# Counting passes of a top-k search: VectorE's share in two halves, one compared plainly and its marks added in the accumulating operation

### What is the reference?

```python
def prompt_attention(q, k, v, iq, iw, ik):          # 32 blocks of 128 queries
    n_sel = min(TOPK_MAX, t // 4)                   # 256
    scores = indexer_scores(iqb, iwb, ik)           # sum_h w * relu(q_idx . k_idx)
    scores = jnp.where(key_pos <= qpos, scores, -jnp.inf)
    _, idx = lax.top_k(scores, n_sel)
    valid = idx <= qpos
    return selected_attention(qb, gather_rows(k, idx), gather_rows(v, idx), valid)
```

### What was edited?

VectorE's part of a pass becomes two instructions on half of its keys each. The first is a plain `tensor_scalar` compare that writes marks (0 or 1, bf16). The second is a `scalar_tensor_tensor` that compares the other half, adds the marks of the first, and accumulates the sum. Between them VectorE does at most one block of attention logits. For the high-half passes the first half's int16 values are copied once per tile, contiguous, into `packed`. The rates in the planning code follow (`per_key`), a pass has a greater fixed cost there, and ScalarE's share is held between 0.25 and 0.55 where it was 0.125 to 0.875. To make room, the tie scan keeps two chunks of 1024 and the `excess` step follows each chunk, where it took 2048 keys after all scans; ScalarE's junk output is narrower.

```diff
-        key = ...; junk = sb("at_junk", [P, SEQ], mybir.dt.int8); ... runs = sb("at_runs", [P, SEQ], BF16); ...
+        key = ...; junk = sb("at_junk", [P, SEQ * 9 // 16], mybir.dt.int8); ... runs = sb("at_runs", [P, 2, 1024], BF16);
+        hits = sb("at_hits", [P, SEQ * 3 // 8], BF16); packed = sb("at_packed", [P, SEQ * 3 // 8], mybir.dt.int16); ...
+        per_key = lambda i: 0.65e-3 if i < 16 else 0.78e-3
-            pieces = [... for x in [("scan", x) for x in parts(t, 1024)] + [("excess", x) for x in parts(t, 2048)] + [("join", 0)]]
+            pieces = [... for x in [(what, x) for x in parts(t, 1024) for what in ("scan", "excess")] + [("join", 0)]]
-            v += 0.2 * len(passes)
+            v += 0.35 * len(passes)
-            counts = sum(L(t) for t, i in shared) * VECTOR * SCALAR / (VECTOR + SCALAR)
+            counts = sum(L(t) * per_key(i) * SCALAR / (per_key(i) + SCALAR) for t, i in shared)
-                share = (ahead / len(shared) + VECTOR * N) / (VECTOR + SCALAR) / N
-                n_act = 32 * round(N / 32 * min(max(share, 0.125), 0.875))
+                share = (ahead / len(shared) + per_key(i) * N) / (per_key(i) + SCALAR) / N
+                n_act = 16 * round(N / 16 * min(max(share, 0.25), 0.55))
...
-                def count(t, i, src, value, n):
+                def compare(t, i, src, value, n):
                     e.wait_ge(sem("thr", t), event(t, n))
+                    half_ = splits[t, i] // 2
+                    ch.ready()
+                    ch.then(e.tensor_scalar(hit(t, i), src[:, 0:half_], value, None, ALU.is_ge))
+
+                def count(t, i, src, value):
                     ch.ready()
                     wait(e, sem("found", t), found(t, i))
-                    e.tensor_scalar(junk[:, used(t, 0, N)], src[:, 0:N], value, None, ALU.is_ge, ALU.add, accum_out=cD[:, x:x + 1]).then_inc(sem("found", t), 1)
+                    half_, x = splits[t, i] // 2, side(t)
+                    e.scalar_tensor_tensor(hit(t, i), src[:, half_:2 * half_], value, hit(t, i), ALU.is_ge, ALU.add, accum_out=cD[:, x:x + 1]).then_inc(sem("found", t), 1)
...
+                            widest = max(splits[t, k] for k in range(16)) // 2
+                            ch.then(e.tensor_copy(first_half[:, 0:widest], src[:, 0:widest]))
+                        compare(t, i, first_half, value, n)
...
-                    for t, what, i in pieces:
-                        find(t, what, i)
-                        for one in left[:per]:
-                            read_logits(*one)
+                    for one in pieces:
+                        begin(*one)
+                        for logits in left[:1]:
+                            read_logits(*logits)
+                        finish(*one)
+                        for logits in left[1:per]:
+                            read_logits(*logits)
```

More of the change, by code:

```diff
@@ L662, in phase_attend @@
         r = sb("at_relu", [P, 3, 2, CUT])
-        key = sb("at_key", [P, 2, SEQ]); junk = sb("at_junk", [P, SEQ], mybir.dt.int8); mark = sb("at_mark", [P, SEQ], BF16); runs = sb("at_runs", [P, SEQ], BF16); drop = sb("at_drop", [P, 2, SEQ], BF16)
+        key = sb("at_key", [P, 2, SEQ]); junk = sb("at_junk", [P, SEQ * 9 // 16], mybir.dt.int8); mark = sb("at_mark", [P, SEQ], BF16); runs = sb("at_runs", [P, 2, 1024], BF16);
+        hits = sb("at_hits", [P, SEQ * 3 // 8], BF16); packed = sb("at_packed", [P, SEQ * 3 // 8], mybir.dt.int16); drop = sb("at_drop", [P, 2, SEQ], BF16)
         flips = sb("at_flips", [P, CUT], I32); causal = sb("at_causal", [P, P]); early = sb("at_early", [P, 3 * P], BF16)
@@ L745, in phase_attend @@
                     due(base + 4, "mask", (t, what, 0))
-            pieces = [(t, *x) for t in group_of(k - 2) for x in [("scan", x) for x in parts(t, 1024)] + [("excess", x) for x in parts(t, 2048)] + [("join", 0)]]
+            pieces = [(t, *x) for t in group_of(k - 2) for x in [(what, x) for x in parts(t, 1024) for what in ("scan", "excess")] + [("join", 0)]]
             for n, x in enumerate(pieces):
@@ L796, in phase_attend @@
                     continue
-                share = (ahead / len(shared) + VECTOR * N) / (VECTOR + SCALAR) / N
-                n_act = 32 * round(N / 32 * min(max(share, 0.125), 0.875))
+                share = (ahead / len(shared) + per_key(i) * N) / (per_key(i) + SCALAR) / N
+                n_act = 16 * round(N / 16 * min(max(share, 0.25), 0.55))
                 splits[t, i] = N - n_act
-            ahead = max(min(ahead + sum(VECTOR * splits[x] - SCALAR * (L(x[0]) - splits[x]) for x in shared), 4.0), -4.0)
+            ahead = max(min(ahead + sum(per_key(x[1]) * splits[x] - SCALAR * (L(x[0]) - splits[x]) for x in shared), 4.0), -4.0)
         with nc.Block() as block:
@@ L905, in count @@
                     at, x = slice(splits[t, i], L(t)), side(t)
-                    e.activation(junk[:, used(t, at.start, at.stop)], src[:, at], ACT.Sign, bias=bias, scale=-1.0, accum_out=cA[:, x:x + 1]).then_inc(sem("cnt", t), 1)
+                    e.activation(junk[:, first(t) * 9 // 16:first(t) * 9 // 16 + L(t) - splits[t, i]], src[:, at], ACT.Sign, bias=bias, scale=-1.0, accum_out=cA[:, x:x + 1]).then_inc(sem("cnt", t), 1)
                 def find(t, what, i):
@@ L1103, in fresh_keys, with hit, values, begin @@
                     ch.then(e.tensor_tensor(raw, raw, flips[:, 0:w], ALU.bitwise_xor))
-                def count(t, i, src, value, n):
+                def hit(t, i):
+                    at = first(t) * 3 // 8
+                    return hits[:, at:at + splits[t, i] // 2]
+                def compare(t, i, src, value, n):
                     e.wait_ge(sem("thr", t), event(t, n))
+                    half_ = splits[t, i] // 2
+                    ch.ready()
+                    ch.then(e.tensor_scalar(hit(t, i), src[:, 0:half_], value, None, ALU.is_ge))
+                def count(t, i, src, value):
                     ch.ready()
                     wait(e, sem("found", t), found(t, i))
-                    N, x = splits[t, i], side(t)
-                    e.tensor_scalar(junk[:, used(t, 0, N)], src[:, 0:N], value, None, ALU.is_ge, ALU.add, accum_out=cD[:, x:x + 1]).then_inc(sem("found", t), 1)
-                def find(t, what, i):
+                    half_, x = splits[t, i] // 2, side(t)
+                    e.scalar_tensor_tensor(hit(t, i), src[:, half_:2 * half_], value, hit(t, i), ALU.is_ge, ALU.add, accum_out=cD[:, x:x + 1]).then_inc(sem("found", t), 1)
+                def values(t, i):
+                    keys, x = key[:, half(t), used(t, 0, L(t))], slice(side(t), side(t) + 1)
+                    if i < 16:
+                        return keys.bitcast(I16).rearrange("p (n k) -> p n k", k=2)[:, :, 1], packed[:, first(t) * 3 // 8:], thr[:, x], i + 1
+                    return keys, keys, thr[:, x] if i < 32 else thr1[:, x], i + 2
+                def begin(t, what, i):
                     N, x = L(t), slice(side(t), side(t) + 1)
                     keys = key[:, half(t), used(t, 0, N)]
-                    high = keys.bitcast(I16).rearrange("p (n k) -> p n k", k=2)[:, :, 1]
                     low = keys.bitcast(U16).rearrange("p (n k) -> p n k", k=2)[:, :, 0]
-                    if what == "pass" and i < 16:
+                    if what == "pass":
+                        src, first_half, value, n = values(t, i)
                         if i == 0:
@@ L1127, in find @@
                             e.memset(thr[:, x], -0.5).then_inc(sem("thr", t), 1)
-                        count(t, i, high, thr[:, x], i + 1)
-                    elif what == "pass":
-                        count(t, i, keys, thr[:, x] if i < 32 else thr1[:, x], i + 2)
+                            widest = max(splits[t, k] for k in range(16)) // 2
+                            ch.then(e.tensor_copy(first_half[:, 0:widest], src[:, 0:widest]))
+                        compare(t, i, first_half, value, n)
                     elif what == "build":
@@ L1136, in find, with finish @@
                         e.scalar_tensor_tensor(keys, mark[:, used(t, 0, N)], 131072.0, low, ALU.min, ALU.add).then_inc(sem("thr", t), 1)
+                def finish(t, what, i):
+                    if what == "pass":
+                        src, first_half, value, n = values(t, i)
+                        count(t, i, src, value)
                 def mask(t, what, x):
@@ L1147, in mask @@
                         a, b = x
-                        part, seam = used(t, a, b), first(t) + a
+                        part, n = used(t, a, b), a // 1024
                         e.wait_ge(s["equal"], t - 1)
                         ch.ready()
-                        ch.then(e.tensor_tensor_scan(runs[:, part], mark[:, part], mark[:, part], runs[:, seam - 1:seam] if a else SHIFT * BIG, ALU.add, ALU.bypass))
```

(5 more changed lines are left out.)

### What does the profiler show before the change?

How to read it: one execution, slowest core, us unless ns; L and a number is a source line. 1 busy time by engine, 2 the same in 40 slices (tenths; PEclk the granted TensorE clock), 3 DMA queues, 4 the chain that set the end, 5 groups by cost and what they waited for, 6 DMA issues and landing times. The chain is left out here.

```text
span 6965.6 us, 109293 instructions
## 1 busy us (share of the span) xinstructions
PE 6170.4 (89%) x36862; PEld 3839.1 (55%) x36862; DVE 4272.6 (61%) x9687; ACT 4092.7 (59%) x6364; POOL 1750.0 (25%) x4379
## 2 busy tenths in 40 slices
PE   6999999799999999999999989798999699999960
PEld 2888888234444444444444455574555467767740
DVE  1555555698988888989999986544666510011027
ACT  0555555799998899999999987322333122222125
POOL 0111111253311223333333322001111133333335
PEclk8999999999999999999999999979999799999985
DMA  6111111000000000000000000333333388888888
GB/s 220 43 43 48 45 47 33 10 8 6 8 8 6 6 6 6 7 7 9 9 9 8 8 7 7 129 122 94 100 105 100 135 327 333 328 324 336 326 307 311
DMA packets 282078, 695.46 MB, mean 100 GB/s; under 512 B 105301, under 2 KB 151381, under 8 KB 241652
## 3 DMA queue, kind: packets, MB, share of 16 engines
q0 software_dynamic: 68256, 424.70, 16.5%
q1 hardware_dynamic: 210176, 251.94, 11.1%
q10 hardware_dynamic: 3190, 13.05, 0.5%
HBM read 552.03 MB, written 137.70 MB: 99 GB/s over the span
## 5 line engine op out<-in xcount | busy, mean ns | idle before, releaser
L1110 DVE TENSOR_SCALAR_CACHE_REDUCE at_junk<-at_key,at_thr 128x1376 int8<-128x1376 f32 (+50 forms) x990 | 1484.0, 1507 | 56.4 <-POOL at_thr L872 29.4
L906 ACT ACTIVATE at_junk<-at_key,at_thr 128x1056 int8<-128x1056 f32 (+48 forms) x990 | 1106.6, 1120 | 70.6 <-POOL at_thr L872 51.7
L1169 DVE CUSTOM_DVE_ANT_0 at_sm<-at_pS,at_drop 128x512 f32<-128x512 f32 (+3 forms) x1136 | 715.2, 646 | 119.8 <-PE at_pS L996 117.9
L996 PE MATMUL at_pS<-keep_KT,at_q 64*128 64x512 f32 (+3 forms) x2304 | 616.0, 611 | 85.2 <-DVE at_mx L1169 81.6
L1027 PEld LDWEIGHTS at_pT<-keep_ident,at_sm 128*128 128x128 f32 x4224 | 463.0, 142 | 397.4 <-issue 363.9
L955 ACT ACTIVATE at_pt_sb<-at_pT 128x1024 f32<-128x1024 f32 (+2 forms) x576 | 547.2, 950 | 161.0 <-PE at_pT L1027 158.4
L1027 PE MATMUL at_pT<-keep_ident,at_sm 128*128 128x128 f32 x4224 | 592.3, 282 | 6.7 <-ACT at_sm L948 3.6
L1038 PE MATMUL at_pO<-at_pt_sb,keep_V 128*64 128x128 f32 x8448 | 594.8, 282 | 0.7 <-DVE at_oT L1182 0.7
L862 POOL TENSOR_SCALAR at_kk<-at_cnt_act 128x1 f32<-128x1 f32 x960 | 231.3, 241 | 1412.8 <-ACT at_junk L906 1314.1
L2197 DVE TENSOR_TENSOR ex_gu<-ex_pg,ex_sg 128x256 f32<-128x256 f32 x96 | 40.8, 425 | 878.8 <-ACT ex_sg L2179 878.8
L1007 PE MATMUL at_pD<-keep_IKT,at_iq 32*128 32x512 f32 (+3 forms) x2060 | 558.9, 619 | 8.8 <-ACT at_relu L930 8.1
(11 more groups left out here) (447 smaller groups left out, 10468.1 us busy)
## 6 DMA issues: line engine op xcount, KB each, us to landing
scratch_ys<-ex_y SPq DMA_DIRECT2D x96, 512.0 KB, 2.6
scratch_x<-mx_x SPq DMA_DIRECT2D x33, 512.0 KB, 6.5
scratch_h<-mx_h SPq DMA_DIRECT2D x33, 512.0 KB, 2.6
cb_x<-scratch_x SPq DMA_DIRECT2D x33, 512.0 KB, 5.5
pj_x<-in_x_prompt SPq DMA_DIRECT2D x32, 512.0 KB, 3.4
mx_x<-in_x_prompt SPq DMA_DIRECT2D x32, 512.0 KB, 5.8
out_y_prompt<-cb_out SPq DMA_DIRECT2D x32, 512.0 KB, 4.6
scratch_qT<-pj_qT SPq DMA_DIRECT2D x33, 384.0 KB, 2.5
```

What stands on the lines that cost most here:

```text
L906: e.activation(junk[:, used(t, at.start, at.stop)], src[:, at], ACT.Sign, bias=bias, scale=-1.0, accum_out=cA[:, x:x + 1]).then_inc(sem("c ...
L996: last = e.matmul(pS[:, kv, 0:w], Q[rows, t % 4, p, :], KT[rows, c * CUT:c * CUT + w], start=True, stop=True)
L1110: e.tensor_scalar(junk[:, used(t, 0, N)], src[:, 0:N], value, None, ALU.is_ge, ALU.add, accum_out=cD[:, x:x + 1]).then_inc(sem("found", t), 1)
L1169: e.tensor_tensor_reduce(sm[:, kv, at:at + w], pS[:, kv, 0:w], gone, -HD ** -0.5, -NEG, ALU.add, ALU.min, mx[:, pair(t, p) % 2, kv, c:c + ...
```

### How fast was the old version?

| | before |
|---|---|
| time, median of 3 | 6959.16 us (6956.03 to 6963.37) |
| the profiled execution | span 6965.6 us |
| VectorE (DVE) busy | 4272.6 us, 61% of the span |
| ScalarE (ACT) busy | 4092.7 us, 59% |
| TensorE (PE) busy | 6170.4 us, 89% |
| GpSimd (POOL) busy | 1750.0 us, 25% |

### Did it help?

The kernel now needs 1.4% more time.

| | after |
|---|---|
| time, median | 7060.47 us (7046.3 to 7065.32), against 6961.26 us for the kernel before beside it |
| ratio to before | 1.0135, 95% interval 1.0121 to 1.0150: slower by about 99 us |
| profiled span | 7044.5 us |
| VectorE busy | 4184.3 us (was 4272.6) |
| ScalarE busy | 3983.1 us (was 4092.7) |

VectorE is busy 88 us less and ScalarE 110 us less, and the kernel takes 99 us more. The loss lies in the attention stage. Its last output block is written at 4517.7 us of the span, where it was at 4427.4; the stage began within 2 us of where it did.

The account below looks back on a forecast made before the run. VectorE and ScalarE were taken to bound the kernel together from 1300 to 4300 us. Net 170 us off VectorE and some 40 off ScalarE make 210; half is 105, taken as 85, giving 6875 us, range 6820 to 6930.

Parts of the forecast that it names:

- The rates: VectorE's counting passes: accumulating compare 1.04 ns a key, plain float32 compare about 0.52, contiguous int16 0.26.
- the one assumed rate: VectorE's plain compare of contiguous int16 keys: no row had a rate, so 0.26 ns a key was assumed.
- the rival path to a slower kernel: VectorE's int16 compare runs at 1.04 ns, costing 235 us more there: near 7010 us; chance of slower 0.08.
- The step that failed: Attention stage: VectorE and ScalarE share savings, so about half of 210 us, 105, comes back; 85 taken.

### Why was the prediction wrong?

**What was expected and what came.** The forecast was 6875 us, with 6820 to 6930 as its range; the kernel took 7060.47 us, against 6961.26 before: 1.35% slower instead of 1.2% faster.

**The main cause.** The change makes VectorE's second instruction of a pass read two tensors from SBUF, the keys and the marks. While such an instruction runs, GpSimd's small operations do not finish: 555 of the 583 that began under one ended after it. In the kernel before with a second tensor input added to its count, an operation of 0.19 us that started 0.05 us behind a 1.58 us count took 1.59 us. GpSimd computes every threshold, in a chain of three such operations, while VectorE counts for the other tile. In the changed kernel the chain grew from 0.96 to 1.49 us on average, ScalarE's idle time before its counts from 71 to 271 us, and VectorE's waits for a threshold from 32 to 118 us. With only the second tensor input taken away (the marks left out of the sum, the durations on VectorE the same to 1%) the changed kernel took 6991.94 us, ratio 1.0038: about 68 of the 99 us. With ScalarE's share as free as before the change in both, taking it away was worth 84 us (1.0113 to 0.9992). And with nothing but a second tensor input given to the count of the kernel before, that kernel took 7147.15 us, ratio 1.0249. The cause is shown in both directions.

The Trainium skill has the rule, in "SBUF — State Buffer", section "SBUF: two separate sides": the port pair that VectorE and GpSimd share is an exclusive lock, held for the whole instruction by whichever starts first, a GpSimd operation or a VectorE instruction in a two-port fast mode or, where the GpSimd operation reads SBUF, one with two SBUF inputs. The traces agree: GpSimd's `at_delta`, which reads SBUF, took 1.03 us on average when begun under a second half, 0.49 under the plain compare, 0.30 under the accumulating compare of the kernel before, and 0.31 with VectorE idle. That the plain compare runs in such a fast mode is read from its rate, 0.26 to 0.54 ns a key where the accumulating one takes 1.04; no view names the mode.

**The split.** The change also holds ScalarE's share of a pass between 0.25 and 0.55. The prediction did not ask what that range does. In the kernel before it alone cost 0.77% (7026.32 us); undoing it in the changed kernel gave back only about 15 us, less than the intervals tell apart, but about 32 us once the second tensor input was gone (1.0038 to 0.9992, intervals apart). It is the smaller cause. Undone one after the other, 68 us for the second tensor input and then 32 for the range make up the 99; in the other order they are 84 and 15. By the planning code the splits lie at one of the two limits, or within 0.01 of it, in 682 of 990 passes (178 before the change, with the limits 0.125 and 0.875), and give VectorE 1.38 million keys where the prediction took 1.19; in the kernel before it had 1.23 million, where the prediction took 1.15.

**The rates and the work saved.** The rates were right. Over its 480 compares of packed int16 keys a straight line gives 0.26 ns a key, as assumed, and 0.54 over the float32 ones; that 0.26 was the one assumed rate, and the rival path to a slower kernel was hung on it. It was the wrong rival: the loss came by an engine that the prediction never mentions. An added instruction cost 0.21 us beside its keys where 0.15 was taken, some 60 us in all. With that and the keys above, VectorE's counting, compares and sums together, is 1434 us (933, 317 and 185) for 1484, a far smaller saving than forecast, and ScalarE's is 986 for 1107, a larger one. Over the whole span VectorE is busy 88 us less where 170 were forecast and ScalarE 110 where 40 were: the sum, 198 for 210, came out near by errors that cancel.

**The step that failed.** "A count is split between the two engines, so what one saves is shared, and the stage gives back about half of the sum." This took the stage as bound by the busy time of two engines and overlooked that each pass needs a threshold from the third. The signs of it stood in the trace before: `at_thr` operations reached 2.4 us where a scan or a scalar_tensor_tensor ran on VectorE, and took 0.30 under the accumulating counts.

```profile
3963.42 2.35 DVE L1156 SCALAR_TENSOR_TENSOR at_mark<-at_runs,at_need,at_mark 128x2048 bf16<-128x2048 bf16 x1
3963.45 2.41 POOL L872 TENSOR_SCALAR at_thr<-at_delta,at_thr 128x1 f32<-128x1 f32 x1
```

The step failed a second time, too: with the second tensor input gone and the split widened, VectorE and ScalarE were busy 86 and 109 us less than before from 1300 to 4500 us, the stage ended only 24 us sooner, and the kernel was level with before (0.9992, 0.9980 to 1.0005). Idle time of the two engines grew in place of their work.

**What is open.** Where that second part went. It is not the logits put between the halves alone: with them moved behind, the waits for logits fell from 189 to 110 us and the ratio was 0.9981. Taking idle matmuls away does not bring it back: with fewer of them the granted clock fell (0.97 to 0.86 at the start of the stage) and the kernel took 6987.47 us; what they cost at an unchanged clock stays open. The plain compare still stretches GpSimd's operations (1.13 us for a chain of three, for 0.96), and TensorE is busy up to 475 of 500 us; neither was tested by itself. Two things point to TensorE. In the kernel with one tensor input and the free share, with the logits moved behind, ScalarE's waits for it came to 288 us, where they were 206 with the logits between and 223 before the change. And the planning code, which sizes the idle matmuls by the work that it expects on the other two engines, emits 172 thousand idle columns after the change and 194 thousand before it; at the price of the two runs that took away 105 and 120 thousand (0.4 and 0.8% of the time) that is an estimated 6 to 10 us, and no run puts the columns back.

### What carries over to other kernels?

Before changing the form of a frequent instruction on VectorE, look at what GpSimd does at that time. If it has small operations on the path of others, an instruction with a second tensor input in SBUF delays them by the whole rest of it, even where it takes as long as the one it replaces; read the mean duration of GpSimd's small operations, not its busy share. And where several in-order engines meet in every step, saved busy time is not yet saved time: here 86 and 109 us less work on two engines moved the end of the stage by 24 us and left the kernel's time where it was. Ask of each wait what ends it.

### What did the runs show of the hardware?

- A plain compare with float32 or int16 in and bf16 out also holds GpSimd's operations back (`at_delta` took 0.53 and 0.37 us for 0.30), though it has one tensor input; the compare that accumulates does not (0.30 us, in 259 cases over two kernels).
- The second tensor input may be a single zero read over and over: GpSimd waits all the same, and the count itself is hardly slower (1521 ns on average, 1507 without).
- Idle matmuls were worth their time: taking some 60% of their columns out of the kernel before lowered the granted clock of 1300 to 1800 us from 0.98 to 0.87 and cost 0.76% (7012.4 us).
